# Two decoder layers on eight cores: the order of work in the first blocks, at the hand-over to the FFN and in layer 1's first block

## The edit

The arithmetic is the same; steps change places, two kinds are split, and one load goes in smaller pieces.

- In the written-out list of layer 0 "wst" comes after the first block, the gate projection of block 1 ahead of qkv of block 2, "bias" after that qkv, the square of tile 2 ahead of pv of block 1, its rstd ahead of block 1's transposes, and its four scalings and modulations are dealt out: one before "to", one after "rope" of block 3, one between and one behind the exponentials of block 2.
- At the hand-over "fq" takes an argument for the half of the features: `squares_ffn` squares four of the eight slices at a time. Of the first square one half comes at the end of the last block but two, the other in the last block but one, "fn" and "fr" stand ahead of "pv", "fx" 1 stands in the last block, ahead of the mask, "fx" 2 ahead of the residual additions, and "fx" 3 ahead of "pv". In layer 0 qn and rope of the sample block come before the "to" and "z" of block 17.
- In layer 1's first full block PE does the qkv of block 3 between the two scores (argument 1), ACT's part of it comes later (argument 2), and the bias products come after "pv".
- `load_heads` loads quarters, in the first loads as in the last pass of layer 0, where they follow the down weights 3 to 6.

```diff
--- before.py
+++ after.py
@@ -126,12 +126,15 @@
     if l == 0:
         B0, B1, B2, B3 = blks[0:4]
         start, g0, g1, T2 = 2, gelus(T0), gelus(T1), tiles[2]
-        steps = heads_of(B0) + heads_of(B1) + [("tqk", B0, 0)] + heads_of(B2) + [("tqk", B1, 0), ("wst", l, 0), ("bias", l, 0), ("bias", l, 1)]
+        x2 = [[(k, T2, j) for k in ("xr", "h")] for j in range(4)]
+        steps = heads_of(B0) + [("wst", l, 0)] + heads_of(B1) + [("tqk", B0, 0)]
+        steps += g0[0:1] + [("lnst", B1, 0), ("qkv", B2, 0), ("bias", l, 0), ("bias", l, 1), ("tqk", B1, 0)]
+        steps += [("ss", B2, 0), ("lnr", T0, 0), ("qn", B2, 0), ("rope", B2, 0), ("xh", B1, 0)]
         steps += [("sc", B1, 0), ("mask", B1, 0), ("sc", B1, 1), ("mask", B1, 1)]
-        steps += g0[0:1] + [("pv", B1, 0), ("on", B1, 0), ("lnst", B1, 0), ("lnr", T0, 0), ("xh", B1, 0)]
-        steps += heads_of(B3) + [("tqk", B2, 0)]
-        steps += g1[0:1] + g0[1:] + [("lnst", B2, 0)] + g1[1:] + [("lnst", B3, 0)]
-        steps += [("to", B1, 0), ("z", B1, 0), ("mix", B1, 0), ("lnr", T1, 0), ("xh", B2, 0)] + norm(T2)
+        steps += g1[0:1] + g0[1:] + [("lnst", B2, 0), ("sq", T2, 0)]
+        steps += [("pv", B1, 0), ("on", B1, 0), ("qkv", B3, 0), ("tqk", B2, 0)]
+        steps += g1[1:] + [("lnst", B3, 0), ("nrm", T2, 0), ("lnr", T1, 0), ("ss", B3, 0)] + x2[0]
+        steps += [("to", B1, 0), ("z", B1, 0), ("mix", B1, 0), ("qn", B3, 0), ("rope", B3, 0), ("xh", B2, 0)] + x2[1]
     else:
         steps = gelus(T0)
         steps = steps[:1] + heads_of(blks[0]) + steps[1:] + heads_of(blks[1])
@@ -161,36 +164,47 @@
         steps += [("mix", unmixed, 0)] if unmixed else []
         steps += unscaled
         unmixed, unscaled = None, []
+        if l == 0 and i == 2:
+            steps += x2[2]
         steps += [("wo", T0, p) for p in late] + [("xadd", T0, p) for p in late]
         steps += [("wo", before, p) for p in h1]
         if tail == 0:
-            steps += [("fx", 2, 0)]
+            steps += [("fx", 1, 0)]
+        if tail == 1:
+            steps += [("fq", 1, 0)]
+        early = proj if l == 1 and i == 1 else None
+        if early:
+            steps += [("qkv", early, 1)]
         if last and after:
             steps += [("lnr", after, 0)]
         steps += [("mask", B, 0), ("sc", B, 1)] if attn else []
+        if tail == 0:
+            steps += [("fx", 2, 0)]
+        if l == 0 and i == 2:
+            steps += x2[3]
         steps += [("xadd", before, p) for p in h1]
-        if tail == 1:
-            steps += [("fq", None, 0)]
         if last and after:
             steps += [("xh", after.full[0], 0)]
         if first and after2:
             steps += [("sq", after2, 0)]
-        if l == 1 and i == 1:
-            steps += [("bias", l, 0), ("bias", l, 1)]
         if long:
             steps += [("wo", before, p) for p in h2]
         if i > 1:
             steps += ada(2 if l == 0 else 1, B)
-        steps += [("qkv", proj, 0)] if proj else []
+        steps += [("qkv", proj, 2 if early else 0)] if proj else []
         steps += [("tqk", blks[i + 1], 0)] if i + 1 < len(blks) else []
         steps += [("mask", B, 1)] if attn else []
         if last:
             steps += xs[2]
-        steps += [("pv", B, 0)] if attn else []
         if tail == 1:
             steps += [("fn", None, 0), ("fr", None, 0)]
         if tail == 0:
-            steps += [("fx", 3, 0), ("ff", None, 0)]
+            steps += [("fx", 3, 0)]
+        steps += [("pv", B, 0)] if attn else []
+        if l == 1 and i == 1:
+            steps += [("bias", l, 0), ("bias", l, 1)]
+        if tail == 0:
+            steps += [("ff", None, 0)]
         if B.samp:
             steps += [("up", 0, 0), ("ot", B, 0)]
         if long:
@@ -200,8 +214,11 @@
         steps += [("ss", proj, 0)] if proj else []
         steps += [("on", B, 0)] if attn else []
         if B.samp:
-            steps += [("fq", None, 1)]
+            steps += [("fq", 0, 1), ("fq", 1, 1)]
         heads_on = [("qn", proj, 0), ("rope", proj, 0)] if proj else []
+        if tail == 2 and not long:
+            steps += heads_on + [("fq", 0, 0)]
+            heads_on = []
         if long:
             steps += heads_on
         else:
@@ -222,7 +239,9 @@
         if not long:
             steps += [("xadd", before, p) for p in h2]
         if tail == 1:
-            steps += [("fx", 0, 0), ("fx", 1, 0)]
+            steps += [("fx", 0, 0)]
+        if tail == 2 and long:
+            steps += [("fq", 0, 0)]
     assert not pairs_left
     end = [[("wo", tiles[-1], p), ("xadd", tiles[-1], p)] for p in range(4)]
     steps += [("up", 1, 0), ("fn", None, 1), ("cv", 0, 0), ("fr", None, 1), ("fx", 0, 1), ("fx", 1, 1)] + end[0]
@@ -595,7 +614,7 @@
                             f0 = (2 * arg + c) * 128
                             ins = group(bank_of(kind, X, arg)[:, c * N:c * N + N], [(WU[:, k, f0:f0 + 128], hA[T.par][:, k, T.lo:T.W]) for k in range(8)])
                         ins.then_inc(*PE_U.up((T.n, arg)))
-                    elif kind == "qkv":
+                    elif kind == "qkv" and arg != 2:
                         B, T = X, X.T
                         h_ready(T)
                         i = blks.index(B)
@@ -846,7 +865,7 @@
                     elif kind == "h":
                         modulate_x(T, j)
 
-            def squares_ffn(A, q):
+            def squares_ffn(A, q, k0=0, k1=8):
 
                 x0, w, c, pw = A.pieces[q]
                 if A.p > 0:
@@ -856,7 +875,7 @@
                     e.wait_ge(*PE_QKV.at(plans[A.l][1][-1].n))
                     e.wait_ge(*PE_U.at((plans[A.l][0][-1].n, 1)))
                     e.wait_ge(*DVE_X.at((tile_holding(A.l, x0 + w - 1).n, 7)))
-                e.activation(hF[:, :, c:c + w], XT[:, :, x0:x0 + w], AF.Square).then_inc(*ACT_NORM.up((A.n, q, "sq")))
+                e.activation(hF[:, k0:k1, c:c + w], XT[:, k0:k1, x0:x0 + w], AF.Square).then_inc(*ACT_NORM.up((A.n, q, "sq" if k1 == 8 else "first")))
 
             def rstd_ffn(A, q):
                 w = A.pieces[q][1]
@@ -946,7 +965,7 @@
                         else:
                             e.wait_ge(*DVE_WST.at((l, 1)))
                         e.activation(P[:, arg, :, :], S[:, :, :], AF.Exp, scale=0.125)._wait_ge(*PE_SC.at((B.n, arg))).then_inc(*ACT_P.up((B.n, arg)))
-                    elif kind == "qkv":
+                    elif kind == "qkv" and arg != 1:
                         B, i = X, blks.index(X)
                         c0 = 64 * B.h0
 
@@ -982,7 +1001,7 @@
                             e.wait_ge(*PE_WO.at((T.n - 2, 3)))
                         e.activation(mixT[T.par][:, 0:4, B.b * 128:B.b * 128 + 128], heads(PVb[:, 0:512], 4, 128), AF.Copy)._wait_ge(*PE_TO.at(B.n)).then_inc(*ACT_MIX.up(B.n))
                     elif kind == "fq":
-                        squares_ffn(passes[l][0], arg)
+                        squares_ffn(passes[l][0], arg, 4 * X, 4 * X + 4)
                     elif kind == "fr":
                         rstd_ffn(passes[l][0], arg)
                     elif kind == "fx":
@@ -1283,9 +1302,9 @@
                 W, name, S = ((WZ, "w_in_z", WINZ_IN), (WU, "w_in_u", WINU_IN))[part]
                 e.dma_start(out=W[:, :, :], in_=I[name][l * 128:(l + 1) * 128, :].rearrange("p (k c) -> p k c", k=8)).then_inc(*S.up(l, 16))
 
-            def load_heads(l, half):
+            def load_heads(l, part):
                 src = I["w_in_q"][l * 128:(l + 1) * 128, :].rearrange("p (k c) -> p k c", k=8)
-                e.dma_start(out=WQ[:, 4 * half:4 * half + 4, :], in_=src[:, 4 * half:4 * half + 4, :]).then_inc(*WINQ_IN.up(l if half else (l, "first"), 16))
+                e.dma_start(out=WQ[:, 2 * part:2 * part + 2, :], in_=src[:, 2 * part:2 * part + 2, :]).then_inc(*WINQ_IN.up(l if part == 3 else (l, part), 16))
 
             def load_ada(j):
                 e.dma_start(out=WAp[(j + 1) % NSLOT][:, :, :], in_=I["w_ada"][j * 128:(j + 1) * 128, :].rearrange("p (k c) -> p k c", k=8)).then_inc(*WAP_IN[(j + 1) % NSLOT].up(j, 16))
@@ -1313,8 +1332,8 @@
             for j in range(NPRE):
                 e.dma_start(out=WAf[j][:, :, :], in_=I["w_ada"][j * 128:(j + 1) * 128, :].rearrange("p (k c) -> p k c", k=8)).then_inc(*WAF_IN[j].up(j, 16))
             e.dma_start(out=idb[:], in_=I["ident"][:, :]).then_inc(*IDB_IN.up(0, 16))
-            for half in range(2):
-                load_heads(0, half)
+            for part in range(4):
+                load_heads(0, part)
             e.dma_start(out=tab, in_=I["tables"][:, 0:2304]).then_inc(*TAB_IN[0].up(0, 16))
             e.dma_start(out=msk[:, :, :, :], in_=I["masks"].rearrange("p (m b n) -> p m b n", m=3, b=2)).then_inc(*MSK_IN.up(0, 16))
             load_win(0, 0)
@@ -1416,7 +1435,7 @@
                                 load_win(1, (f - 19) // 2)
                     for m in range(NWD, 8):
                         load_down(l, A.p, m)
-                        if l == 0 and A.last and m - NWD < 2:
```

(1 more changed line is left out.)

## The computation

```
h = rmsnorm(x, g_attn) * (1 + sc_a) + sh_a          # sc, sh, g from silu(c) @ w_ada + b_ada
q, k, v, zu, zv = split(h @ w_in)                   # 512 | 128 | 128 | 512 | 512
q, k = rope(rmsnorm(q, g_q)), rope(rmsnorm(k, g_k))
a = softmax over a window of 128 keys, with a sink per head, @ v
u = gelu(zu); vg = layernorm(gelu(zv), 4 groups)
s = u * (tril(w_s) @ vg + b_s)                      # in chunks of 128 tokens
x = x + g_a * (concat(a, s) @ w_out)
h = rmsnorm(x, g_ffn) * (1 + sc_f) + sh_f
conv = causal depthwise convolution of width 3 over h @ w_ffn_in      # 1024 -> 5632
gate, up = split(conv)
x = x + g_f * ((silu(gate) * up) @ w_ffn_out)       # 2816 -> 1024
```

## Baseline

| | |
|---|---|
| three runs | 1714.82, 1716.44 and 1963.33 us, median 1716.44 |
| the profiled execution | 1717.37 us |
| its span on the slowest core | 1715.5 us (cores: 1700.0 to 1715.5) |
| PE busy | 1578.6 us, 92% |
| PE weight loads | 996.3 us, 58% |
| DVE busy | 1119.6 us, 65% |
| ACT busy | 989.4 us, 58% |
| POOL busy | 710.3 us, 41% |
| chain that ended last | PE 78%, DMA 5%, DVE 5%, ACT 5%, issue 4%, POOL 2% |

### One profiled run, no edit

How to read it: one execution, slowest core, us unless ns; L and a number is a source line. 1 busy time by engine, 2 the same in 40 slices (tenths; PEclk the granted TensorE clock), 3 DMA queues, 4 the chain that set the end, 5 groups by cost and what they waited for, 6 DMA issues and landing times.

```text
span 1715.5 us, 32778 instructions; the slowest of 8 cores (1700.0 to 1715.5 us)
## 1 busy us (share of the span) xinstructions
PE 1578.6 (92%) x11572; PEld 996.3 (58%) x11572; DVE 1119.6 (65%) x2227; ACT 989.4 (58%) x1794; POOL 710.3 (41%) x959
## 2 busy tenths in 40 slices
PE   1569999979999999999998899997999999999998
PEld 1246666645555555555555566665666666656665
DVE  0335667759962997469923666685997399638962
ACT  2365776666662666257706777755666266617750
POOL 3345767615430444034413576662444044304430
PEclk9879999989999999999999999998899999999999
DMA  9944755518663766347495132023676397638736
GB/s 178 212 80 81 133 92 106 69 31 146 118 108 53 114 113 109 71 70 132 87 173 102 29 48 39 14 29 72 118 130 108 68 183 125 111 59 179 127 64 132
DMA packets 69789, 172.23 MB, mean 100 GB/s; under 512 B 12992, under 2 KB 34880, under 8 KB 68608
## 3 DMA queue, kind: packets, MB, share of 16 engines
q0 software_dynamic: 56080, 148.48, 52.4%
q1 hardware_dynamic: 13552, 21.66, 4.1%
HBM read 301.47 MB, written 11.49 MB: 182 GB/s over the span
## 4 chain that ended last, share of the span: by engine, by line
PE 78%; DMA 5%; DVE 5%; ACT 5%; issue 4%; POOL 2%; DVEq 0%; ACTq 0%; POOLq 0%; SPq 0%
PE ps_qkv L515 20%; PE ps_ring L515 20%; PE ps_pv L774 17%; PE ps_scores L515 13%; PE ps_ring L716 4%; DMA sb_OV<-w_in_q 2%; DMA sb_OV<-w_ffn_out 1%; ACT sb_OV L881 1%; PE ps_pv L515 1%; DVE sb_OV L1188 1%; DMA sb_OV<-w_ada 1%; PE ps_scores L651 1%; ACT sb_OV L948 1%; ACT sb_OV L957 1%; POOL sb_OV L1387 0%
## 5 line engine op out<-in xcount | busy, mean ns | idle before, releaser
L1406 POOL TENSOR_TENSOR sb_OV<-sb_OV 128x368 bf16<-128x368 f32 (+2 forms) x264 | 260.5, 988 | 521.0 <-ACT sb_OV L911 438.2
L515 PE MATMUL ps_qkv<-sb_OV 128*128 128x370 bf16 (+4 forms) x2048 | 367.9, 334 | 24.1 <-DMA sb_OV<-w_in_q 12.1
L515 PE MATMUL ps_ring<-sb_OV 128*128 128x370 bf16 (+5 forms) x2312 | 370.5, 316 | 4.3 <-ACT sb_OV L974 2.3
L774 PE MATMUL ps_pv<-sb_OV 128*128 128x368 bf16 (+2 forms) x2112 | 348.7, 327 | 10.9 <-DVE sb_XT L1234 7.3
L515 PEld LDWEIGHTS ps_ring<-sb_OV 128*128 128x128 bf16 x2312 | 220.8, 98 | 138.4 <-issue 11.8
L515 PEld LDWEIGHTS ps_qkv<-sb_OV 128*128 128x128 bf16 x2048 | 202.1, 100 | 167.1 <-issue 43.5
L774 PEld LDWEIGHTS ps_pv<-sb_OV 128*128 128x128 bf16 x2112 | 208.2, 99 | 148.6 <-issue 19.4
L515 PE MATMUL ps_scores<-sb_OV 128*128 128x370 bf16 (+2 forms) x1408 | 241.5, 324 | 0.0
L515 PEld LDWEIGHTS ps_scores<-sb_OV 128*128 128x128 bf16 x1408 | 137.3, 98 | 89.6
L906 ACT ACTIVATE sb_OV<-ps_qkv,sb_small 128x368 f32<-128x368 f32 (+2 forms) x180 | 119.7, 666 | 105.4 <-PE ps_qkv L515 105.4
L906 ACT ACTIVATE sb_OV<-ps_ring,sb_small 128x368 f32<-128x368 f32 (+2 forms) x172 | 114.3, 666 | 107.2 <-PE ps_ring L515 107.2
(11 more groups left out here) (146 smaller groups left out, 1864.9 us busy)
## 6 DMA issues: line engine op xcount, KB each, us to landing
sb_OV<-w_ffn_in POOLq DMA_DIRECT2D x132, 512.0 KB, 6.0
sb_OV<-w_ffn_out POOLq DMA_DIRECT2D x48, 704.0 KB, 8.7
sb_OV<-w_ada POOLq DMA_DIRECT2D x35, 512.0 KB, 9.4
sb_XT<-w_ada POOLq DMA_DIRECT2D x13, 512.0 KB, 8.9
sb_XT<-xT SPq DMA_DIRECT2D x6, 1024.0 KB, 7.8
yT<-sb_XT SPq DMA_DIRECT2D x2, 2944.0 KB, 13.6
sb_XT<-xT POOLq DMA_DIRECT2D x4, 1024.0 KB, 35.9
sb_OV<-w_out POOLq DMA_DIRECT2D x2, 2048.0 KB, 36.6
```

The source lines that it names most:

```text
L515: ins = e.matmul(out, a, b, start=i == 0, stop=i == len(pairs) - 1)
L774: ins = e.matmul(PS[4 + u % 2][:, 0:B.OW], WD[n % NWD][:, f, :], actT[:, f, o:o + B.OW], start=f == 0, stop=f == NF - 1)
L1406: e.tensor_tensor(actT[:, f, o:o + B.OW], conv[0][i][:, 0:B.OW], conv[1][i][:, 0:B.OW], ALU.mult)._wait_ge(*ACT_SILU.at((A.n, v))).then_in ...
```

## A guess before measuring

TensorE's path was taken as the bound, with some 104 us of idle in the stages worked on. Terms 8.5 + 2.5 + 3.9 + 1.0 + 0.5 = 16.4 us off a 1715.5 span gave 1700 us, range 1692 to 1711.

## Measured

New time over old: 0.9924, so faster.

| | before | after |
|---|---|---|
| median | 1715.63 us (4 runs, 1713.67 to 1963.33) | 1702.82 us (4 runs, 1700.24 to 1721.45) |
| ratio, 95% interval | | 0.9924 [0.9902, 0.9947] |
| the profiled execution | 1717.37 us | 1700.24 us |
| mean span of the 8 cores | 1708.1 us | 1694.7 us |

What follows compares the result with a forecast made beforehand.

Steps and rivals of the forecast that it cites:

- Front (a): Layer 0's front: "wst" ahead of block 1's heads; mask wait until 57.3 hidden with about 1 us to spare.
- Front (b) to (d): Layer 0's front: gate projection before block 2's qkv, bias products following, shorter TensorE run; last gelu 4.5 us earlier.
- Front (e): End of layer 0's front: tile 2's square and norm earlier, scalings between exponentials; 10.4 instead of 14.9 us, 4.5 gained.
- Hand-over, layer 0: Attention to FFN in layer 0: earlier key store and reordered scalings bring the first up projection 2.5 us sooner.
- Down projection: Layer 0's last pass: w_in_q quarters land the fifth down weight sooner, removing wait and cold stretch; 3.9 us on core 1.
- Layer 1's first block: Block 3's qkv fills the wait between scores, bias products later; transposes 1.5 us earlier, taken at 1.0 us.
- Hand-over, layer 1: Attention to FFN in layer 1, no key store in the way: earlier scaling and exponential, taken at 0.5 us.
- (A): Hand-overs and down projection give little; front alone 8.5 and about 1, so 1707 us; chance 0.2.
- (B): First loads: each DMA has fixed time even in a full queue; front 3.8 us later, 1704 us; chance 0.05.
- (C): TensorE stays at 2.4 GHz before block 4's qkv and both first up projections; up to 5 us more, 1695; chance 0.12.
- (D): Front: late w_in_z stalls the gate projection and all behind it; 1721 us if it lands at 85; chance 0.03.
- (E): Behind the front: following work waited for something else, half the front's gain lost; 1704 to 1706 us; chance 0.1.

Runs made afterwards that it cites:

- the second: The changed kernel measured and profiled again, nothing altered, beside its variant on the same chip: 1699.75 us, ratio 0.9903 to the kernel before.

## Afterwards

### Why the prediction came out

**The total.** 16.4 us were predicted on core 1; the spans' mean fell by 13.4 us in the first profile and by 15.2 in the second, and the stages add up to 14.3. The terms were not all right. On core 1 itself the span fell by 16.8 us (1715.5 to 1698.7), and that this is so close is luck: 5.1 us of it lie behind the third up projection of layer 1 and 2.7 in layer 0's steady blocks, which the change doesn't touch, while its L got 1.3 us longer and its FFN passes of layer 0 1.7.

- **Front (a), masks hidden:** as laid out, 57.27 against 57.3. But the prediction costed it at nothing and looked only at whether it did harm. It is the step that brings the gain ahead of the norm.
- **Front (b) to (d), the gate projection ahead:** this step failed. It started at 63.91 (63.65 predicted) and the run behind the scores did get shorter, by some 4 us (19.1 to 14.8) where 4.5 were booked. But the scores came about that much later than they would have without it: the second ones end at 73.1 us in the kernel with the gate in its old place and at 75.8 to 77.5 with it ahead. The prediction compared with the kernel before, in which the masks' products hold the bias back, and so booked the gain of (a) to (d). The run without this step gives F 102.1 against 102.3 with it. The 4.5 us had about the right size (3.9 in the mean; on core 1 the last gelu ends at 92.89 instead of 95.84, 3.0 us earlier) and a wrong owner.
- **Front (b), the clock:** block 2's qkv was taken at 2.4 GHz and done at 69.9. It took 3.72 us with a granted clock of 0.74 and ended at 71.0, where one with a clock of 1.00 takes 2.76 (at 83.99 in the same kernel). It was 1.1 us late, and the second exponential, at 77.38, missed the 76.3 of (c) by as much.
- **Front (e), the norm:** 4.5 predicted, 4.4 to 4.5 by experiment; square at 83.99, block 4's qkv 10.3 us behind the last gelu's end (92.89 to 103.14), predicted 10.4.
- **Hand-over, layer 0:** 2.5 predicted, 1.3 measured. The mis-sized term is the store's time: taken from the earlier trace rows as if it moved with its issue, while it ends with the stream of up weights. The lower bound named it and the value left it out. That the first up projection of core 1 came 11.0 us earlier (352.58), as predicted, is no evidence for the term: 7.6 us of it come from the front, 0.7 from the hand-over (29.5 to 28.8 us from the sample block's qkv) and 2.7 from the steady blocks between, which the change doesn't touch.
- **Down projection:** the mechanism as predicted; on core 1 no wait for a weight, 14.72 us for each pair, 3.5 us in all (65.1 to 61.6) where 3.9 were predicted. Two other cores still wait once, 1.4 and 2.0 us, where the prediction had nothing above 0.5. In the mean over the profiles 2.7 us.
- **First loads:** 0 predicted. The first qkv is about 1 us later, and in the changed kernel it costs the time nothing only because w_in_z's wait covers it. The prediction did not name that cover.
- **Layer 1's first block:** transposes at 10.0 where 10.2 was expected, but worth 0.7 us up to block 4's qkv instead of 1.0, as the cold stretch behind them gives the rest back; the prediction had this at up to 1.7. And "bias products behind pv" is a loss of 1.0 us, which it had not priced.
- **Hand-over, layer 1:** 0.5 predicted, 0.6 measured in the hand-over alone and 1.0 in the mean of all profiles, within the bounds. But it comes from slow cases avoided and not, as laid out, from instructions that start earlier on every core.

**The rivals.** (A) fell with the hand-over and down runs, though its figure for the hand-over was half true. (B) fell with the quarters alone: at most 2.4 us where it had 3.8. (C) didn't occur: the clock fell ahead of the first up projection as before (4.45 us at 352.58). (D) did not decide, but its place was right: in the five profiles with the whole front order and the loads in their old order TensorE waits for w_in_z on every core, 1.4 to 5.2 us, and block 4's qkv comes 37.4 to 38.3 us behind the gate projection that this load starts. So the front now stands on that load, for a move that brings next to nothing; with the gate in its old place there is no such wait. (E) fell with the front alone.

### What to carry to other kernels

When several steps are moved at once, cost each against the new order without it, not against the old kernel: a gain goes to the step that frees the late engine, and a neighbour that only fills the wait may be worth nothing (the gate projection: 3.7 us out of one leg, about as much into another). A store or load that is issued earlier into a busy stream may land when it did before; look at what else is in the stream before counting the difference. Work moved off an engine's path is free only if no other engine gets its part of it (here two additions on DVE) on the chain that is late. And cut the time into stages before crediting a part: the whole of a core here came out right with several parts wrong.

### What the hardware did that was not expected

The same wait costs the clock on one core and not on another. At the turn of the last FFN pass every core does the same instructions and TensorE idles 3.0 us for a residual addition of DVE. In the kernel before (busy times by stretch, core 1 and then core 3; the columns of rows 2):

```profile
1500.00:1550.00 50.00, 46.96 (x284) 28.47 (x283) 19.08 (x42) 10.95 (x22) 1.59 (x3) 0.93 0.35 72
...
1500.00:1550.00 50.00, 46.96 (x302) 29.26 (x300) 28.54 (x61) 19.09 (x44) 8.60 (x12) 1.00 0.47 112
```

Both are busy for 46.96 us of 50, but core 1 has a granted clock of 0.93 and gets 284 matmuls done, core 3 has 1.00 and 302. From the third up projection of layer 1 to the end the cores take 504.4 us, or 506 to 510 when such a stretch occurs, in changed and unchanged kernels alike. That is up to 6 us of difference between cores that no order of work here explains, and more than most of the terms above; what decides it stays open. Layer 1's attention stage has such places too: from block 4's qkv to the sample block's pv the cores of the kernel before take 216.1 to 218.5 us, and the difference lies in two legs alone, 15.5 to 16.3 us right behind that qkv and 28.0 to 29.8 in the last leg, while the legs between agree to 0.1 us.
